# Last attention head: the order in which ScalarE takes the late gates' silu and the transposed tile's copy

### Which function is being tuned?

```python
s = jnp.einsum('bhmqd,bhmkd->bhmqk', qb, k_all).astype(jnp.float32) * (ATT_DK ** -0.5)
p = jax.nn.softmax(s, axis=-1)
a = (p[:, :, 0] - lam * p[:, :, 1]).astype(v_all.dtype)
o = jnp.einsum('bhqk,bhkd->bhqd', a, v_all)
...
o = rms_norm(o, subln_g) * (1.0 - lambda_init)
o = o.reshape(o.shape[0], o.shape[1], ATT_WIDTH)
y = (o * jax.nn.silu(z)) @ w_out          # z = h @ w_z, one 128-wide tile of z for each head
```

### What was edited?

ScalarE's stream of the last head: the four late gates of heads 3 to 6 go through silu, in place in `z_s`, before the fifth gate is taken. The fifth is then taken from PSUM with silu in place of a copy. The copy of the transposed tile's group 0 comes next. VectorE's last gate product waits for the fifth gate's own semaphore in place of `late_silu`; GpSimd's four products wait for `late_silu` as before.

```diff
             for t in LAST_COPIES[s]:
+                last = t == HEADS - 1
+                if last:
+
+                    act.wait_ge(z_done, HEADS - 1)
+                    nc.scalar.activation(z_s[:, 0:(LATE_Z - 1) * WIN], z_s[:, 0:(LATE_Z - 1) * WIN],
+                                         ACT.Silu).then_inc(late_silu, 1)
                 act.wait_ge(z_ready, t + 1)
-                nc.scalar.activation(z_s[:, (t - EARLY_Z) * WIN:(t - EARLY_Z + 1) * WIN],
-                                     late_z_psum(t), ACT.Copy).then_inc(z_done, 1)
-
-        act.wait_ge(z_done, HEADS)
-        nc.scalar.activation(z_s[:, 0:LATE_Z * WIN], z_s[:, 0:LATE_Z * WIN], ACT.Silu).then_inc(late_silu, 1)
+                nc.scalar.activation(z_s[:, (t - EARLY_Z) * WIN:(t - EARLY_Z + 1) * WIN], late_z_psum(t),
+                                     ACT.Silu if last else ACT.Copy).then_inc(z_done, 1)
+
         copy_transposed(g, 0)
         copy_transposed(g, 2)
         squares(g)
@@ VectorE, last head
         norm(g)
         dve.wait_ge(normed, HEADS)
-        dve.wait_ge(late_silu, 1)
+        dve.wait_ge(z_done, HEADS)
         nc.vector.tensor_mul(keep.og[:, g, :], keep.og[:, g, :],
                              z_s[:, (g - EARLY_Z) * WIN:(g - EARLY_Z + 1) * WIN]).then_inc(last_gated, 1)
```

### What did one profiled run look like?

How to read it: one execution, slowest core, us unless ns; L and a number is a source line. 1 busy time by engine, 2 the same in 40 slices (tenths; PEclk the granted TensorE clock), 3 DMA queues, 4 the chain that set the end, 5 groups by cost and what they waited for, 6 DMA issues and landing times. The chain is left out here.

```text
span 507.1 us, 7896 instructions; the slowest of 8 cores (503.5 to 507.1 us)
## 1 busy us (share of the span) xinstructions
PE 464.6 (92%) x3140; PEld 431.7 (85%) x3140; DVE 342.9 (68%) x456; ACT 247.5 (49%) x436; POOL 149.8 (30%) x108
## 2 busy tenths in 40 slices
PE   2387999997999999999999999999998979999993
PEld 2386999886889889889889979989988969999992
DVE  1366666479779769688778788766571543998834
ACT  2656764254635435526525544633564145677622
POOL 1667441111420110241111151111013026976222
PEclk9999899998999999999999999999998988888886
DMA  7997792240494100376020348020196645757301
GB/s 233 334 295 245 270 336 66 66 142 1 129 305 147 45 39 2 126 227 230 1 83 2 125 141 267 9 84 0 53 263 205 186 146 179 210 192 211 123 2 41
DMA packets 21205, 73.09 MB, mean 144 GB/s; under 512 B 2736, under 2 KB 4144, under 8 KB 21040
## 3 DMA queue, kind: packets, MB, share of 16 engines
q1 hardware_dynamic: 21168, 72.58, 44.8%
HBM read 72.05 MB, written 0.52 MB: 143 GB/s over the span
## 5 line engine op out<-in xcount | busy, mean ns | idle before, releaser
L330 PE MATMUL keep_ps<-at_wv_hi,at_h_hi 128*128 128x256 f32 x320 | 91.5, 286 | 0.0
L330 PE MATMUL keep_ps<-at_wv_lo,at_h_hi 128*128 128x256 f32 x320 | 90.3, 282 | 0.0
L330 PE MATMUL keep_ps<-at_wv_hi,at_h_lo 128*128 128x256 f32 x320 | 90.3, 282 | 0.0
L621 ACT ACTIVATE at_prob<-keep_ps,at_peak 79x1280 f32<-79x1280 f32 x32 | 42.4, 1326 | 83.8 <-DVE at_peak L816 47.9
L816 DVE TENSOR_REDUCE at_peak<-keep_ps 79x1 f32<-79x1280 f32 x32 | 47.5, 1484 | 42.4 <-PE keep_ps L370 42.4
L741 POOL TENSOR_SCALAR at_prob<-at_prob,at_weight 79x1280 f32<-79x1280 f32 x16 | 21.4, 1337 | 148.7 <-DVE at_weight L825 148.4
L1134 PE MATMUL keep_ps<-cf_h,cf_unit 128*128 128x158 f32 (+1 forms) x384 | 60.5, 330 | 3.7 <-ACT cf_h L1292 3.7
L1134 PEld LDWEIGHTS keep_ps<-cf_h,cf_unit 128*128 128x128 f32 x384 | 59.9, 225 | 3.9 <-issue 3.9
L330 PEld LDWEIGHTS keep_ps<-at_wv_hi,at_h_lo 128*128 128x128 f32 x320 | 61.8, 193 | 0.0
L330 PEld LDWEIGHTS keep_ps<-at_wv_hi,at_h_hi 128*128 128x128 f32 x320 | 60.8, 190 | 0.7
L330 PEld LDWEIGHTS keep_ps<-at_wv_lo,at_h_hi 128*128 128x128 f32 x320 | 60.7, 190 | 0.0
(11 more groups left out here) (182 smaller groups left out, 872.4 us busy)
## 6 DMA issues: line engine op xcount, KB each, us to landing
cf_unit<-in_w_f SPq DMA_DIRECT2D x40, 512.0 KB, 4.8
at_unit<-in_mod_t SPq DMA_DIRECT2D x32, 512.0 KB, 8.1
at_unit<-in_w_f SPq DMA_DIRECT2D x16, 512.0 KB, 4.6
st_xs<-in_x_t SPq DMA_DIRECT2D x8, 640.0 KB, 8.4
at_unit<-in_w_scale SPq DMA_DIRECT2D x8, 512.0 KB, 9.4
at_unit<-in_w_shift SPq DMA_DIRECT2D x8, 512.0 KB, 9.1
at_kv_raw<-in_w_k SPq DMA_DIRECT2D x8, 512.0 KB, 8.8
at_kv_raw<-in_w_v SPq DMA_DIRECT2D x8, 512.0 KB, 5.5
```

Source lines behind the costliest of these rows:

```text
L330: last = nc.tensor.matmul(out, h[:, kt, tok], w[:, kt // 4, cols], start=(kt == 0 and part == 0), stop=(kt == KT - 1 and part == 2))
L621: nc.scalar.activation(prob_of(g, s), score_banks(g, s), ACT.Exp, bias=peak[0:QROWS, s:s + 1], accum_out=total[0:QROWS, s:s + 1]).then_inc ...
```

### What were the times without the change?

| | |
|---|---|
| time, median of 3 runs | 509.79 us (508.18 to 526.4) |
| the profiled execution's own time | 508.93 us |
| its span, slowest of 8 cores | 507.1 us (others from 503.5) |
| TensorE busy | 464.6 us, 92% |
| VectorE busy | 342.9 us, 68% |
| ScalarE busy | 247.5 us, 49% |
| GpSimd busy | 149.8 us, 30% |
| mean granted TensorE clock | 0.947 |
| DMA | 73.09 MB, 144 GB/s |

### Did it help?

The kernel needs nearly the same time, 0.39% less.

The changed kernel took 507.79 us (median of 20 runs), the kernel before 509.74 us. The ratio is 0.9961 with a 95% interval of 0.9949 to 0.9973: faster by 2.0 us (1.4 to 2.6 us, the interval times 509.74 us), so within 2% but clear of the noise. Both medians are raised a little by executions in which one die ran slower; the ratio leaves these out.

What follows compares the result with a forecast made beforehand. The last head's chain through several engines was taken as the bound, with TensorE idle until ScalarE's late copy. Terms 1.05 + 0.4 = 1.45 us, from the profiled 508.9 us, gave 507.5 us, range 505.6 to 509.3 us.

Steps and rivals of the forecast that it cites:

- The order: Last head: with four gates' silu early, ScalarE copies the transposed tile sooner and product v starts 1.05 us earlier.
- The clock: TensorE behind the gaps before product v: a shorter gap may keep the clock up, returning up to about 1 us; given 0.4.
- the way to a slower kernel: Last head: GpSimd's four products move into VectorE's difference, each holding the other off; transposes up to 1.7 us later, about 509.6 us.
- No table load was added: ScalarE, last head: the new order adds no table load; the 1.28 us load moves into the wait for the fifth gate.

### Why the prediction held, and which term was too small

The main cause of the measured 2.0 us is TensorE's idle time ahead of the product with v (the weighted differences, transposed, times v). It fell from 1.29 to 0.34 us because ScalarE's table load (1.28 us) and gate silu no longer stand in front of the transposed tile's copy. When an unused copy on ScalarE put 0.86 us of that delay back and left the gates early, the kernel took 509.78 us, as before the change (ratio 0.9999, 0.9987 to 1.0011). The shorter idle time itself is worth 0.95 us; the rest is what TensorE's clock did behind it, and its size is less sure.

The prediction was 507.5 us by two terms, 1.05 and 0.4 us; 507.79 us was measured. That the two lie only 0.3 us apart is in part luck: the sum started from 508.9 us, the one profiled execution, where the median before is 509.74 us, and this offset of 0.8 us made up for a gain that was forecast at 1.45 us and came at 2.0 us.

**The order: 1.05 us predicted, 0.95 us measured.** The step was that the silu of four gates fits into ScalarE's 1.97 us of waiting for the fifth gate, that the copy starts when the transposes are done, and that everything up to the norm moves with it. It held on all eight cores: the square starts 4.98 us after the first transpose, and on cores at full clock it was 5.93 us. Product v starts 1.37 us behind the first transpose where the forecast's times give 1.26. Half of this lies in the copy's start, which was put 0.6 us behind the first transpose and came at 0.66 us, and half in the way from the copy's start to product v, put at 0.65 us and measured at 0.71 us. The silu of four gates took 0.73 us where about 0.7 was estimated.

**The clock: 0.4 us predicted, about 1.0 us left over in the kernel's time.** By that measure the term was put too small. The prediction read on one core that the clock fell to 0.50 (the lower of the two levels, 1.2 GHz in place of 2.4) behind the idle time, summed the missing clock to 1.7 us, allowed up to 1 us for it and gave it 0.4. The runs show that a fall costs 1.66 us on a core that has it (7.59 us in place of 5.93 us for the same stretch), and three of eight cores of the profiled execution had it, the slowest core among them. With the idle time filled by four matmuls whose result nobody reads, and nothing else changed, the kernel took 508.24 us, ratio 0.9980 (0.9968 to 0.9993): about 1.0 us (0.4 to 1.6 us) from the clock alone. In that run and in the changed kernel no core of the profiled execution fell in this stretch. Three eighths of 1.66 us would be only 0.6 us. That the kernel waits for the slowest of its cores does not make up the difference, as the span averaged over all cores fell by 0.9 us too; so either more than three cores of eight fall in the other executions, or the filling helps elsewhere as well. That isn't shown.

For the changed kernel the size of this term stays between two readings. Its time leaves 1.0 us beyond the 0.95 us (0.4 to 1.7 us by the interval). But its span averaged over all cores fell by 1.4 us, which leaves 0.4 us, and the granted clock averaged in the same way hardly rose: 0.9490 before, 0.9492 with the change (each with a standard error of about 0.0004), and 0.9508 with the idle time filled. So it isn't shown that the new order won as much in clock as the filling did, and the forecast 0.4 us may lie nearer to this term than the 1.0 us do.

The error lay in reading one core. Of the other seven cores of the same execution, five had the same idle time of 1.29 us with a full clock and a stretch shorter by 1.66 us: both that the fall differs from core to core at equal timing, and its price.

The Trainium skill's page "TensorE: Matmul & The Clock Gate" (Part 1) says that the clock gate goes between two levels only, the lower half of the upper. For this stretch the trace agrees, as windows that lie wholly within the fall read 0.50 and those wholly outside it 1.00. Later in the same execution, from 430 to 490 us, core 0 reads 0.81. Its part "A second HAM failure mode: psum-queue depth-cycling" tells that frequent short idle times between groups of matmuls can make the clock swing. Here the clock fell once, behind idle times of 0.78 and 1.29 us within a few microseconds, on three of eight cores.

**What was named as the way to a slower kernel did not come.** The prediction's way to 509.6 us was that GpSimd's gate products move into VectorE's difference and the two hold each other off. The products did move: they started at 383.69 us, over the last 0.46 us of the difference (382.60 to 384.15 us). The difference kept its 1.55 us on all eight cores. The products took 2.04 us in place of 1.73, and nothing in this stretch waited for them.

**No table load was added,** as predicted: a load of 1.28 us comes ahead of the first silu in either order. The Trainium skill's page "ScalarE: Activation LUTs" ("What ACT_TABLE_LOAD costs") gives about 1283 ns for the load and a further 1380 ns to drain the engine. The load agrees with the trace. The second part is not seen here: the load began at 382.86 us in the kernel before and the silu behind it at 384.16 us, so the measured price is 1.30 us and the measurement decides.

**What stays open.** Averaged over all cores of the executions that the ratios count, the span was 505.2 us before, 504.3 us with the idle time filled, and 503.8 us with the change. The last step is 0.4 us where the stretch itself shows 0.95 us. So the two sizes are sure in the stretch that they come from, and in the time only as far as the intervals say.

The parts around the stretch vary by more than either term. In the profiled executions of both kernels the first transposes started anywhere from 381.6 to 384.6 us. From the start of the last gate product to the end of the span, single cores of the five profiled executions took between 110.1 and 112.4 us, and this comes in the main from a second fall of the clock. TensorE stands idle for 3.66 us ahead of its first matmuls with `cf_h`, which start 19.4 us behind the start of that gate product, and around this idle time the clock falls to 0.50 on every core of these executions, forty in all. On 17 of them the fall took 1.5 to 1.7 us of clock out of TensorE's busy time, and the rest of the kernel took 110.1 to 111.1 us; on the other 23 it took 2.5 to 3.1 us, and the rest took 111.8 to 112.4 us. All five cores whose clock had already fallen between the first transpose and the square are among the 23, and so are 18 of the 35 others; whether the first fall lengthens the second isn't shown. Why the clock fell on some cores and not on others was not tried either.

### What carries over to other kernels?

Where an engine serves both a chain and side work, put the side work, its table load included, into the time in which that engine waits, and let the chain's instruction be the first one behind the event that frees it; the sign of success is that its bracket names the producer as releaser. Price an idle time of TensorE twice: once as itself, and once as what the clock does behind it, read on every core and not on the slowest alone. Start the sum from the median of several executions and not from the profiled one. Where the idle time cannot be removed, a few matmuls into a free bank can be worth trying: here four of them gave 1.0 us (0.4 to 1.6 us), about half of what the reordering did. Merging two instructions gained nothing here, as the engine waits behind them.

### What did the runs show of the hardware?

- An idle time of 1.29 us, with another of 0.78 us shortly before it, halved TensorE's clock for about 3 us on three of eight cores, and one of 1.18 us on two of eight; the others, with the same idle times, kept it. With 0.34 us, or with the idle time filled, no core of a profiled execution lost it in this stretch.
- Around an idle time of 3.66 us further on, TensorE's clock fell to 0.50 on all eight cores in each of the five profiled executions, and the time from there to the end followed how much of the fall lay in busy time (1.5 to 1.7 us of clock or 2.5 to 3.1 us).
- At the lower clock six transposes took 1.00 us in place of 0.58, and the stretch from the first transpose to the square grew from 5.93 to 7.59 us.
- A table load and the silu behind it started 1.30 us apart, the load's own 1.28 us and no more.
- GpSimd's products over the last 0.46 us of VectorE's running difference: the difference stayed at 1.55 us, and the four products went from 1.73 to 2.04 us, with the longest single one at 0.77 us against a median of 0.46 us.
